# Modulation weights by columns and v slice by slice in the opening, gb of the first group one group later, earlier transpositions and tables

## The chip, the cores and the metric

The kernel runs on the 8 cores of one Trainium2 chip. Each core has five engines that run side by side: PE (TensorE, matrix products), DVE (VectorE), ACT (ScalarE), POOL (GpSimd) and SP (SyncE, which here only issues DMAs). They wait for one another through semaphores, and each works through its own queue in order. Products land in PSUM banks, and a bank is written again only when DVE or ACT has emptied it. The metric is the device time of the slowest core in microseconds (us).

## What is computed

One layer of a hybrid trunk. Every core takes one latent sequence of 2048 tokens and two context sequences of 256.

```python
mod = silu(cond) @ w_ada + b_ada
shift, scale, gate = split(mod, 3)
h = rmsnorm(x, norm_g) * (1 + scale) + shift
u, v, g_a, c_q, c_kv, k_rope, g_b = split_in(h @ w_in)
a_out = chunk_mlp(gelu(u), rmsnorm(gelu(v)), w_s) * silu(g_a)
q = rmsnorm(c_q) @ w_uq            # nope and rope parts
ckv = rmsnorm(c_kv)                # keys and values, with a cache for the latent tokens
attn = softmax(q k') v             # the context reads only itself
y = rmsnorm(x + gate * (concat(a_out, attn * silu(g_b)) @ w_o))
```

## The kernel before, in words

Phase A makes everything up to the queries, keys and gates; phase B is the attention in 160 units and the output rows. Only phase A is touched. It runs over 5 groups of 512 tokens: group 0 is the context, groups 1 to 4 the latent tokens. The order of its steps is one list, `PLAN_A`, written by `group_plan(g)`; each engine walks the whole list and executes its own part of every step, so a place in the list is a place in every queue.

The steps of a group: `xsq` and `xrs` make the row factors of x for the next group (ACT squares, then Ln and Exp; DVE scales x into `xn`). `trk` q transposes `xn` on PE into one of two PSUM banks (`tbank`), and DVE (even q) or ACT (odd q) applies scale and shift into `hT`. `v`, `u`, `ck`, `ga`, `gb` are the products with the five weight blocks. `ckr` normalises c_q, c_kv and the rope key; `vr` normalises v into `vn`, from squares made by POOL. `ctq` and `ctk` transpose, `q` and `qr` make the queries, `wprep` prepares the query weights, `mix` is the 128x128 position mixing. In group 0 `ps` makes the context scores, whose exponentials ACT takes; in group 1 `ppv`, `prs`, `pvu` finish the context attention, which needs `gb` of group 0 (in `p_sgb`).

Product steps take the six banks `banks[0..5]` in rotation (`TB.F`), so a product waits for the evacuation of the one six places ahead of it.

The opening: `mod` kc takes 128 rows of `w_ada` (1 MB, 2048 columns). DVE and POOL cast a half each into `ada_b`, and PE adds 16 products to one PSUM bank. Only after the eighth does `modx` (DVE) have shift and scale, and only then can `hT` of group 0 be made and `v` begin. The input weights are staged in float32 where the `w_ada` pieces lay, and cast by DVE (first half) and ACT (second half). SP issues all loads in one order: x, `w_ada`, then w_in of v, u, ck, ga, the small query weights, the next x tiles, gb.

ACT needs a table for each kind of function: one for Silu, one for Gelu, one for Ln with Exp. The load stands right before the first function that needs it.

## Time and profile before

| what | us |
|---|---|
| median of 3 runs | 591.22 (590.83 to 592.0) |
| profiled execution | 594.73 |
| its span, slowest core (core 0) | 593.1 |
| spans of the eight cores | 589.2 to 593.1 |
| PE busy in the span | 519.8 (88%) |
| DVE, ACT, POOL busy | 405.9, 376.3, 74.0 |

Phase A ends and the first attention unit starts at about 290 us of the span. The profiled execution is 3.5 us above the median of the timed ones, and 1.6 us of it lie outside the span of its slowest core.

### The profile page before, as it was taken

To read this page: it belongs to the slowest core of one execution; us is meant where nothing else is said; L and a number is where in the kernel's file an instruction comes from. 1 tells how busy PE (TensorE), PEld (TensorE's weight loads), DVE (VectorE), ACT (ScalarE), POOL (GpSimd) and SP (SyncE) were. 2 spreads that over 40 slices of the span, in tenths; PEclk is the share of its full clock that TensorE was granted. 3 is DMA by queue.
4 is the path that set the end of the run, shared out by engine and by line. 5 is a ranking of instruction groups with operands and counts; after the bars stand their busy time and mean duration, and the time that the engine had idled before them with its cause. 6 is when DMAs were issued, how large, how long until landed. Compare 5 with 4: busy or idle time off the path is not lost.

```text
span 593.1 us, 11850 instructions; the slowest of 8 cores (589.2 to 593.1 us)
## 1 busy us (share of the span) xinstructions
PE 519.8 (88%) x3722; PEld 255.4 (43%) x3754; DVE 405.9 (68%) x548; ACT 376.3 (63%) x596; POOL 74.0 (12%) x71
## 2 busy tenths in 40 slices
...
DMA  8999974042103100005693216120312222040424
GB/s 226 331 323 336 344 166 142 2 133 36 20 5 138 19 1 1 2 0 73 111 220 131 72 37 212 44 102 2 129 51 73 72 73 72 28 158 30 142 73 178
DMA packets 20058, 63.90 MB, mean 108 GB/s; under 512 B 4512, under 2 KB 5408, under 8 KB 17952
## 3 DMA queue, kind: packets, MB, share of 16 engines
...
## 4 chain that ended last, share of the span: by engine, by line
PE 68%; DVE 9%; issue 7%; ACT 7%; DMA 5%; POOL 2%; SPq 0%; DVEq 0%; ACTq 0%; POOLq 0%
PE p_A L685 14%; PE p_M L685 9%; PE p_A L484 9%; PE p_O L685 8%; PE p_O L484 4%; DMA s_sgb<-w_ada 4%; DVE s_accD L1531 3%; PE p_A L493 2%; PE p_M L537 2%; POOL s_sga L1610 2%; ACT s_PT L1101 2%; DVE s_xn L1190 2%; PE p_A L474 2%; ACT s_hT L959 1%; PE p_O L786 1%
## 5 line engine op out<-in xcount | busy, mean ns | idle before, releaser
L1101 ACT ACTIVATE s_PT<-p_A 128x1024 bf16<-128x1024 f32 x160 | 162.9, 1023 | 60.3 <-PE p_A L686 46.2
L1531 DVE TENSOR_TENSOR s_accD<-s_accD,s_PT 128x1024 f32<-128x1024 f32 x126 | 154.1, 1223 | 9.8 <-DVE s_accD L1527 0.5
L685 PE MATMUL p_A<-s_QpT,s_ckvT 64*128 64x512 bf16 x320 | 117.0, 377 | 3.3 <-ACT s_PT L1101 1.6
L686 PE MATMUL p_A<-s_QpT,s_ckvT 64*128 64x512 bf16 x320 | 117.5, 379 | 0.0
L685 PEld LDWEIGHTS p_A<-s_QpT,s_ckvT 64*128 64x128 bf16 x320 | 29.7, 93 | 60.5 <-issue 50.3
L1264 DVE TENSOR_REDUCE s_ss<-s_sga 128x4 f32<-128x512 f32 x20 | 13.6, 685 | 55.0 <-POOL s_sga L1610 55.0
L685 PE MATMUL p_O<-s_PT,s_ckv_tok 64*128 64x512 bf16 x160 | 48.3, 378 | 0.7 <-DVE s_yres L1500 0.4
L686 PE MATMUL p_O<-s_PT,s_ckv_tok 64*128 64x512 bf16 x160 | 48.4, 379 | 0.0
L686 PE MATMUL p_A<-s_QrR,s_KrT 64*128 64x512 bf16 x128 | 48.3, 377 | 0.0
L685 PE MATMUL p_A<-s_QrR,s_KrT 64*128 64x512 bf16 x128 | 48.1, 376 | 0.0
L685 PE MATMUL p_M<-s_PT,s_ckv_tok 64*128 64x512 bf16 x156 | 46.8, 376 | 0.2
L686 PE MATMUL p_M<-s_PT,s_ckv_tok 64*128 64x512 bf16 x156 | 46.9, 377 | 0.0
L523 PE MATMUL p_A<-s_sc_b,s_hT 128*128 128x2 bf16 x128 | 4.5, 165 | 35.6 <-POOL s_hT L1596 21.1
L1610 POOL TENSOR_TENSOR s_sga<-s_vt 128x512 f32<-128x512 f32 x20 | 22.5, 1127 | 94.9 <-ACT s_vt L974 94.9
L686 PEld LDWEIGHTS p_A<-s_QpT,s_ckvT 64*128 64x128 bf16 x320 | 29.8, 93 | 0.0
L959 ACT ACTIVATE s_hT<-p_M,s_shT,s_g1T 128x512 bf16<-128x512 bf16 x20 | 14.4, 774 | 21.4 <-PE p_M L537 19.9
L484 PE MATMUL p_A<-s_hT,s_w_in_gb 128*128 128x512 bf16 x109 | 26.5, 389 | 0.3 <-issue 0.2
L1615 POOL TENSOR_TENSOR s_vt<-s_vt,s_g_v_bc 128x512 f32<-128x512 f32 x20 | 25.9, 1296 | 2.9
L484 PE MATMUL p_A<-s_hT,s_w_in_ga 128*128 128x512 bf16 x108 | 25.6, 379 | 0.7 <-DVE s_QrU L1312 0.4
L1358 DVE TENSOR_TENSOR s_ut<-s_ut,s_sga 128x512 f32<-128x512 f32 x20 | 13.6, 691 | 17.7 <-ACT s_sga L1010 17.7
L685 PEld LDWEIGHTS p_O<-s_PT,s_ckv_tok 64*128 64x128 bf16 x160 | 15.0, 94 | 17.9 <-issue 2.1
L685 PEld LDWEIGHTS p_M<-s_PT,s_ckv_tok 64*128 64x128 bf16 x156 | 14.5, 93 | 16.4 <-issue 1.3
...
## 6 DMA issues: line engine op xcount, KB each, us to landing
s_xres<-xs SPq DMA_DIRECT2D x15, 512.0 KB, 3.7
ys<-s_yres SPq DMA_DIRECT2D x12, 512.0 KB, 2.7
s_xin<-xs SPq DMA_DIRECT2D x8, 512.0 KB, 5.4
s_wo_st<-w_o SPq DMA_DIRECT2D x8, 512.0 KB, 4.2
s_xin<-xp SPq DMA_DIRECT2D x4, 512.0 KB, 8.9
...
```

The costliest lines, as they stand in the source:

```text
L474: ins = pe.matmul(bank[i][:, 0:n], lhsT=h[:, i * 128:(i + 1) * 128], rhs=w, start=(kc == 0), stop=(kc == 7))
L484: ins = pe.matmul(bank, lhsT=w_in[key][:, kc * 512 + h * 128:kc * 512 + (h + 1) * 128], rhs=hT[g % 2][:, kc * 512:(kc + 1) * 512], start=( ...
L493: ins = pe.matmul(bank[:, 0:n], lhsT=hT[g % 2][:, kc * 512 + t * 128:kc * 512 + (t + 1) * 128], rhs=w_in[key][:, kc * n:(kc + 1) * n], sta ...
L685: pe.matmul(out_lo, lhsT=lhs_lo, rhs=rhs_lo, start=start, stop=stop, skip_group_check=True)
L686: return pe.matmul(out_hi, lhsT=lhs_hi, rhs=rhs_hi, start=start, stop=stop, skip_group_check=True)
L959: ins = act.activation(out=hT[g % 2][:, kc * 512:(kc + 1) * 512], in_=tb[:, (kc % 2) * 512:(kc % 2) * 512 + 512], func=AF.Identity, scale= ...
L1101: act.activation(out=PT[U % NPT][:, :], in_=psA[U % 2][:, :], func=AF.Exp).then_inc(a_exp, 1)
L1264: dve.tensor_reduce(out=ss[:, 60 + 4 * n:64 + 4 * n], in_=sga[t % 2][:, :].rearrange("p (h d) -> p h d", d=128), op=ALU.add, axis=AX.X).th ...
L1358: dve.tensor_tensor(out=ut[:, h * 512:(h + 1) * 512], in0=ut[:, h * 512:(h + 1) * 512], in1=sga[h % 2][:, :], op=ALU.mult).then_inc(v_tg, 1)
L1531: dve.tensor_tensor(out=ad[:, :], in0=ad[:, :], in1=PT[U % NPT][:, :], op=ALU.add).then_inc(v_acc, 1)
L1610: pool.tensor_tensor(out=sga[t % 2][:, :], in0=vt[t][:, :], in1=vt[t][:, :], op=ALU.mult).then_inc(p_sq, 1)
L1615: pool.tensor_tensor(out=vt[t][:, :], in0=vt[t][:, :], in1=g_v_bc[:, :], op=ALU.mult).then_inc(p_vg, 1)
```

## The change

1. `w_ada` is laid out by columns (`w_adam`): step `mod` c now brings 128 shift and 128 scale columns over all 1024 rows. After it `modx` c has shift and scale of feature slice c, `h` c makes that slice of `hT` (DVE or ACT in turn) and `vk` c adds the v products of that slice to four banks. The v weights come in four pieces of 0.5 MB between the `w_ada` pieces and are cast by ACT. Two `trk` steps open the list, the other two follow `vk` 1 and `vk` 3. All four x tiles of group 0 are loaded first.
2. The small query weights are loaded ahead of ga. DVE makes `w_qr` in a new step `wqr` right after `ck` and casts both halves of ga there, ahead of `ckr`. The first two ga products run half by half, `wprep` stands between ga 1 and ga 2, and `vr` ahead of ga.
3. `xrs` 1 stands ahead of `mix` of group 0. `gb` of group 0 leaves the end of group 0 and follows `u` of group 1. DVE's factor multiplication of `prs` moves into `pvu`.
4. In groups 1 to 3 `trk` 0 stands ahead of `q` 3, `trk` 2 ahead of gb 3 and `trk` 3 ahead of `mix` 1.
5. `set_table(f)`, an activation of one column, loads a table ahead of need: Ln after the last v, Gelu after `vr` and (groups 1 to 3) after the last gb, Silu after the last u (Ln there in group 0).

```diff
-        out += [("ckr", 0), ("ga", 0, 0), ("ga", 0, 1), ("ga", 0, 2), ("ga", 0, 3), ("wprep",), ("ctq", 0), ("vr", 0)]
...
-        out += [("xsq", 1, 2), ("xsq", 1, 3), ("q", 0, 3), ("qr", 0, 1)] + [("mix", 0, t) for t in range(4)] + [("xrs", 1)]
+        out += [("wqr",), ("ckr", 0), ("vr", 0), ("ga", 0, 0), ("ga", 0, 1), ("wprep",), ("ga", 0, 2), ("ga", 0, 3)]
+        out += [("ctq", 0), ("xsq", 1, 0), ("xsq", 1, 1), ("ctk", 0), ("q", 0, 0), ("q", 0, 1), ("qr", 0, 0)]
+        out += [("q", 0, 2), ("xsq", 1, 2), ("xsq", 1, 3), ("q", 0, 3), ("qr", 0, 1), ("xrs", 1)]
+        out += [("mix", 0, t) for t in range(4)]
         out += [("ps", p, c, hh) for p in range(2) for c in range(2) for hh in range(2)]
-        out += [("trk", 1, q) for q in range(4)] + [("gb", 0, h) for h in range(4)]
+        out += [("trk", 1, q) for q in range(4)]
...
+    if g == 1:
+        out += [("gb", 0, h) for h in range(4)]
...
-            ("gb", g, 1), ("q", g, 3), ("trk", g + 1, 0), ("gb", g, 2), ("trk", g + 1, 1), ("qr", g, 1),
-            ("gb", g, 3), ("mix", g, 0), ("trk", g + 1, 2), ("mix", g, 1), ("trk", g + 1, 3), ("mix", g, 2),
+            ("gb", g, 1), ("trk", g + 1, 0), ("q", g, 3), ("gb", g, 2), ("trk", g + 1, 1), ("qr", g, 1),
+            ("trk", g + 1, 2), ("gb", g, 3), ("mix", g, 0), ("trk", g + 1, 3), ("mix", g, 1), ("mix", g, 2),
...
+PLAN_A = [("xst", 0), ("trk", 0, 0), ("trk", 0, 1), ("mod", 0)]
+for _c in range(8):
+    if _c < 7:
+        PLAN_A.append(("mod", _c + 1))
+    PLAN_A += [("modx", _c), ("h", _c), ("vk", _c)]
+    if _c in (1, 3):
+        PLAN_A.append(("trk", 0, (_c + 3) // 2))
...
+            def set_table(func):
+
+                if tables[0] > 0:
+                    act.wait_ge(a_tab, tables[0])
+                tables[0] += 1
+                act.activation(out=cv_f[:, 0:1], in_=cv_f[:, 0:1], func=func, scale=0.0, bias=1.0).then_inc(a_tab, 1)
...
                     act.activation(out=dst, in_=fbank(step), func=AF.Silu).then_inc(fdone(step)[0], 1)
+                    if h == 3 and 0 < g < NG - 1:
+                        set_table(AF.Gelu_apprx_tanh)
...
+                    dve.wait_ge(a_prinv, h + 1)
+                    dve.wait_ge(*fdone(("gb", 0, h)))
+                    dve.tensor_tensor(out=prinv[h], in0=prinv[h], in1=p_sgb[:, h * 512:(h + 1) * 512],
+                                      op=ALU.mult).then_inc(v_prs, 1)
...
+            for p in range(4):
+                load_ada(2 * p)
+                load_ada(2 * p + 1)
+                load_wv(p)
```

Three places in the queues. First PE from the end of group 0 on, before (`L537` is `trk` 1, `L484` gb, `L493` v and `L660` `ppv` of group 1):

```order
L537 MATMUL p_M<-s_ident_b,s_xn 128x128 x32
L484 MATMUL p_A<-s_hT,s_w_in_gb 128x512 x24
L484 MATMUL p_O<-s_hT,s_w_in_gb 128x512 x8
L493 MATMUL p_O<-s_w_in_v,s_hT 128x512 x8
L493 MATMUL p_A<-s_w_in_v,s_hT 128x512 x8
L660 MATMUL p_A<-s_QpT,s_ckv_tok 128x256 x12
L660 MATMUL p_O<-s_QpT,s_ckv_tok 128x256 x4
```

and now (`L577` is `trk`, `L520` v, `L702` `ppv`):

```order
L577 MATMUL p_M<-s_ident_b,s_xn 128x128 x32
L520 MATMUL p_A<-s_w_in_v,s_hT 128x512 x16
L702 MATMUL p_A<-s_QpT,s_ckv_tok 128x256 x4
L702 MATMUL p_O<-s_QpT,s_ckv_tok 128x256 x8
L702 MATMUL p_A<-s_QpT,s_ckv_tok 128x256 x4
L520 MATMUL p_A<-s_w_in_v,s_hT 128x512 x16
```

The 32 gb products (`x24` and `x8`) no longer stand between the transpositions and the v products of group 1. DVE at the same place, before (`L1381` is `qr`, `L1424` `mix`, `L1190` `xrs`, `L1226` the `trk` evacuation):

```order
L1381 CAST s_QrU<-p_A 128x512
L1424 TENSOR_TENSOR s_p_aout<-p_A,s_ut 128x4x128 x3
L1424 TENSOR_TENSOR s_p_aout<-p_O,s_ut 128x4x128
L1173 CAST s_w_in_gb<-s_aout 128x2048
L1190 TENSOR_SCALAR s_xn<-s_xin,s_rst 128x1024 x2
L1190 TENSOR_SCALAR s_xn<-s_QrR,s_rst 128x1024 x2
L1226 TENSOR_SCALAR s_hT<-p_M,s_g1T,s_shT 128x512 x4
```

and now (`L1444` is `qr`, `L1250` `xrs`, `L1487` `mix`, `L1294` `trk`):

```order
L1444 CAST s_QrU<-p_A 128x512
L1250 TENSOR_SCALAR s_xn<-s_xin,s_rst 128x1024 x2
L1250 TENSOR_SCALAR s_xn<-s_QrR,s_rst 128x1024 x2
L1487 TENSOR_TENSOR s_p_aout<-p_A,s_ut 128x4x128 x3
L1487 TENSOR_TENSOR s_p_aout<-p_O,s_ut 128x4x128
L1236 CAST s_w_in_gb<-s_aout 128x2048
L1294 TENSOR_SCALAR s_hT<-p_M,s_g1T,s_shT 128x512 x4
```

The scaling of x moved ahead of the four `mix` evacuations. Second, DVE in group 1 from `vr` on, before (`L1342` is `vr`, `L1364` the factor multiplication, `L1358` ga, `L1353` and `L1354` `ctk`, `L1440` `pvu`, `L1374` q):

```order
L1342 TENSOR_TENSOR s_vn<-s_vt,s_rst 128x512 x4
L1364 TENSOR_TENSOR s_sgb<-s_sgb,s_p_sgb 128x512 x4
L1358 TENSOR_TENSOR s_ut<-s_ut,s_sga 128x512
L1353 COPY s_ckvT<-p_M 128x512
L1354 COPY s_KrT<-p_M 128x512
L1358 TENSOR_TENSOR s_ut<-s_ut,s_sga 128x512
L1440 TENSOR_TENSOR s_p_sgb<-p_A,s_sgb 128x512
L1440 TENSOR_TENSOR s_p_sgb<-p_O,s_sgb 128x512 x2
L1440 TENSOR_TENSOR s_p_sgb<-p_A,s_sgb 128x512
L1358 TENSOR_TENSOR s_ut<-s_ut,s_sga 128x512
L1374 CAST s_QpT<-p_A 128x512
```

and now (`L1411` is `vr`, `L1427` ga, `L1503` the multiplication, `L1507` `pvu`):

```order
L1411 TENSOR_TENSOR s_vn<-s_vt,s_rst 128x512 x4
L1427 TENSOR_TENSOR s_ut<-s_ut,s_sga 128x512
L1422 COPY s_ckvT<-p_M 128x512
L1423 COPY s_KrT<-p_M 128x512
L1427 TENSOR_TENSOR s_ut<-s_ut,s_sga 128x512
L1503 TENSOR_TENSOR s_sgb<-s_sgb,s_p_sgb 128x512
L1507 TENSOR_TENSOR s_p_sgb<-p_A,s_sgb 128x512
L1503 TENSOR_TENSOR s_sgb<-s_sgb,s_p_sgb 128x512
L1507 TENSOR_TENSOR s_p_sgb<-p_O,s_sgb 128x512
L1503 TENSOR_TENSOR s_sgb<-s_sgb,s_p_sgb 128x512
L1507 TENSOR_TENSOR s_p_sgb<-p_O,s_sgb 128x512
L1503 TENSOR_TENSOR s_sgb<-s_sgb,s_p_sgb 128x512
```

The four multiplications moved behind the second ga step, one ahead of each `pvu`. Third, ACT at the boundary of groups 1 and 2, before (`L1023` is gb, `L959` `trk`, `L1051` `qr`, `L974` v, `L943` `xsq`):

```order
L1023 ACTIVATE s_sgb<-p_O 128x512
L959 ACTIVATE s_hT<-p_M,s_shT,s_g1T 128x512 x2
L1051 ACTIVATE s_QrU<-p_A 128x512
L1023 ACTIVATE s_sgb<-p_A 128x512
L959 ACTIVATE s_hT<-p_M,s_shT,s_g1T 128x512 x2
L974 ACTIVATE s_vt<-p_A 128x512 x2
L943 ACTIVATE s_xn,s_ss<-s_xin 128x1024
```

and now (`L1084` is gb, `L1018` `trk`, `L1114` `qr`, `L959` the one-column activation, `L1029` v, `L1004` `xsq`):

```order
L1084 ACTIVATE s_sgb<-p_O 128x512
L1018 ACTIVATE s_hT<-p_M,s_shT,s_g1T 128x512 x2
L1114 ACTIVATE s_QrU<-p_A 128x512
L1084 ACTIVATE s_sgb<-p_A 128x512
L959 ACTIVATE s_cv_f<-s_cv_f 128x1
L1018 ACTIVATE s_hT<-p_M,s_shT,s_g1T 128x512 x2
L1029 ACTIVATE s_vt<-p_A 128x512 x2
L1004 ACTIVATE s_xn,s_ss<-s_xin 128x1024
```

The one-column activation with the Gelu table now stands between the last gb and the last `trk` evacuation.

## Rows read from the trace of the kernel before

**Rows 1.** Cores: span and mean granted TensorE clock of the slowest.
```profile
core 0: 593.1 us, clock 0.983
```

**Rows 2.** Page, section 2: share of 16 DMA engines in 40 equal slices.
```profile
DMA  8999974042103100005693216120312222040424
```

**Rows 3.** Timeline, core 0, the opening: start us, us, engine line op tiles xcount [idle].
```profile
37.87 1.57 POOL L1596 CAST s_hT<-s_sgb 128x1024 bf16<-128x1024 f32 x1 [1.26 <-DMA s_sgb<-w_ada]
...
41.20 3.08 SPq L1706 DMA_DIRECT2D s_KrT<-w_uqnT  x1
...
46.87 4.90 PE L474 MATMUL p_A<-s_w_in_v,s_hT 128*128 128x512 bf16 x11 [2.23 <-ACT s_hT L959]
...
65.50 3.76 DVE L1173 CAST s_w_in_ga<-s_sgb 128x2048 bf16<-128x2048 f32 x2
```

**Rows 4.** DMA issues of the opening: KB each, median us from issue to landing.
```profile
s_KrT<-w_uqnT SPq DMA_DIRECT2D x1, 512.0 KB, 25.3
```

**Rows 5.** Windows, core 0: PE, PEld, DVE, ACT, POOL busy, PEclk, DMA share, GB/s.
```profile
60.00:70.00 10.00, 9.91 (x44) 4.58 (x44) 5.74 (x5) 5.16 (x13) 8.90 (x7) 0.86 0.99 345
```

**Rows 6.** Timeline, from the first ckr work of DVE to the q products.
```profile
73.62 0.48 DVE L1305 TENSOR_SCALAR s_cqn<-p_A,s_rst 128x256 bf16<-128x256 f32 x1 [4.36 <-ACT s_rst L914]
...
77.83 1.29 DVE L1358 TENSOR_TENSOR s_ut<-s_ut,s_sga 128x512 f32<-128x512 f32 x2
...
80.74 1.28 ACT L912 ACT_TABLE_LOAD   x1
...
83.43 2.49 DVE L1342 TENSOR_TENSOR s_vn<-s_vt,s_rst 128x512 bf16<-128x512 f32 x4
...
84.14 1.49 PE L602 MATMUL p_A<-s_cqnT,s_w_qp 128*128 128x512 bf16 x3 [4.55 <-DVE s_w_qp L1249]
```

**Rows 7.** Timeline, end of group 0 to the first v product of group 1.
```profile
93.38 1.41 DVE L1190 TENSOR_SCALAR s_xn<-s_xin,s_rst 128x1024 bf16<-128x1024 f32 x2
...
95.67 1.98 ACT L922 ACTIVATE s_w_in_gb<-s_aout 128x2048 bf16<-128x2048 f32 x1
...
101.03 1.45 ACT L959 ACTIVATE s_hT<-p_M,s_shT,s_g1T 128x512 bf16<-128x512 bf16 x2 [1.25 <-PE p_M L537]
...
101.16 2.13 PE L484 MATMUL p_A<-s_hT,s_w_in_gb 128*128 128x512 bf16 x5 [0.22 <-issue]
...
108.74 1.89 PE L493 MATMUL p_O<-s_w_in_v,s_hT 128*128 128x512 bf16 x8
```

**Rows 8.** Timeline, group 1.
```profile
128.17 2.16 PE L668 MATMUL p_A<-s_aout,s_ones_f 128*128 128x512 f32 x4 [2.84 <-DVE s_rk L1326]
...
134.05 2.50 DVE L1364 TENSOR_TENSOR s_sgb<-s_sgb,s_p_sgb 128x512 f32<-128x512 f32 x4
...
144.01 1.28 DVE L1440 TENSOR_TENSOR s_p_sgb<-p_O,s_sgb 128x512 bf16<-128x512 f32 x2
...
144.44 0.60 PE L602 MATMUL p_A<-s_cqnT,s_w_qp 128*128 128x512 bf16 x2
```

**Rows 9.** Timeline, boundary of groups 1 and 2.
```profile
157.42 0.61 PE L537 MATMUL p_M<-s_ident_b,s_xn 128*128 128x128 bf16 x8
...
159.35 1.45 ACT L959 ACTIVATE s_hT<-p_M,s_shT,s_g1T 128x512 bf16<-128x512 bf16 x2 [1.46 <-PE p_O L501]
...
161.05 5.34 PE L493 MATMUL p_A<-s_w_in_v,s_hT 128*128 128x512 bf16 x24 [1.25 <-ACT s_hT L959]
...
163.07 1.28 ACT L974 ACT_TABLE_LOAD   x1 [2.27 <-PE p_A L493]
...
165.34 1.06 ACT L943 ACTIVATE s_xn<-s_xin 128x1024 bf16<-128x1024 f32 x1
```

**Rows 10.** Timeline, the later wait inside groups 2 and 4.
```profile
174.21 1.92 DVE L1190 TENSOR_SCALAR s_xn<-s_xin,s_rst 128x1024 bf16<-128x1024 f32 x2
...
178.51 1.89 PE L484 MATMUL p_O<-s_hT,s_w_in_u 128*128 128x512 bf16 x8 [0.89 <-DVE s_rk L1326]
...
267.20 1.89 PE L484 MATMUL p_A<-s_hT,s_w_in_u 128*128 128x512 bf16 x8 [0.70 <-DVE s_rk L1326]
```

More of the change, by code:

```diff
@@ L402, in x_tile @@
         def x_tile(n):
+            if n in (2, 3):
+                return xfirst[n % 2]
             if n < 6:
@@ L421, in blk, with h_done @@
             return 3 if g == 0 else g - 1
+        def h_done(kc):
+            if kc % 2 == 1:
+                return tdone(("trk", 0, kc // 2))
+            return (v_h if kc % 4 == 0 else a_h), kc // 4 + 1
         def cast_done(key, half):
+            if key == "v":
+                return a_wv, 4
             if (key, half) in CAST_V:
```

261 lines of the change are left out of this document (147 added, 114 removed).

## The prediction

> **What bounds the kernel now.** I read four views, in this order. The cores first [rows 1]: core 0 sets the time, at a mean granted clock of 0.983, and the others end up to 3.9 us sooner. The DMA row of the page next [rows 2], whose first eight slices (15 us each) say that the opening is full of transfers: 8 or 9 tenths busy for the first four slices (to about 60 us), falling after that. So the time at which a weight lands is set by the bytes ahead of it, and a new order of work can't hurry the sum of them. Then the timeline, where PE's own idle gaps are listed. PE starts its first v product at 46.87 [rows 3], is idle 4.55 us before the q products at 84.14 [rows 6], and afterwards only loses 2.84 us in group 1 [rows 8], then 1.25 us at the start of group 2 and 0.89 us inside it [rows 9, 10]. Groups 3 and 4 repeat the last two gaps with 0.97 at their starts and 0.90 and 0.70 inside. After 130 us phase A is PE with little air in it, so a product step that enters there costs its whole length. Phase B is untouched.
>
> **The opening.** Before, the last `w_ada` piece is cast at 37.87 and v starts at 46.87. DMA moves 345 GB/s in a full stretch [rows 5], that is 3.0 us for 1 MB. Now 1.5 MB of v weights come ahead of the last `w_ada` piece: 37.87 + 4.5 = 42.4. Cast (1.57), 16 products, slice, last v slice give about 48 us for the end of v, where it was 56. That is a gain of 8 us, but not for the path. u, ck and ga wait for their bytes, and ga lies behind 1 MB more than before (`w_qr`, `w_uqn` and `w_uk` now go first). `w_uqnT` was issued at 41.20 and landed 25.3 us later [rows 3, 4], at 66.5; ga's second half lay 0.5 MB ahead, 65.0. It now lands at 68.0. DVE casts it (half of 3.76 [rows 3], 1.9) by 69.9, and only then comes `ckr`, since the casts stand ahead of it in DVE's queue. Before, `ckr` began at 73.62, released by ck's squares; those are now done by about 68.5, so the cast is later. From there DVE works without a gap: `ckr` 77.83 - 73.62 = 4.2, `vr` 2.5, two ga multiplications 1.3, two query weights at 0.7 each 1.4 [rows 6]. That is 9.4, to 79.3, and the q products start at 79.9 where they started at 84.14: a lead of 4.2 us. The `w_qr` work (1.8) lies ahead of the cast, in time in which DVE waits for it.
>
> **What the lead is worth at the end of group 0.** ACT has, after `ctq` (79.5), four squares of x at 1.06 [rows 9], two q copies at 0.6 (an estimate, half of a square's columns), and a table load of 1.28: `vr` used to bring in Ln ahead of `xrs` [rows 6], now it stands ahead of ga, and ga's Silu throws it out. So `xrs` is done at about 87.7. DVE scales x (2 x 1.41 [rows 7], 2.8) until 90.6 and only then empties the four `mix` banks (0.62 each, by the like multiplications in [rows 8]) until 93.1. The scores `ps` wait for those banks by the rotation: the third and fourth for `mix` 0 and 1, the fifth and sixth for `mix` 2 and 3. The last exponential ends near 96.2, ACT's gb cast (1.98) near 98.2, its first `trk` evacuation near 99.6, transposition and the second (1.45) near 101.8. Before, that evacuation ended at 101.03 + 1.45 = 102.5 [rows 7]. Of 4.2 us only 0.7 are left. The bounds: 4.2 if ACT keeps pace with PE, or 1 us lost if the scores come later still. I take the worked value, since ACT and DVE are both full from 84 to 98.
>
> **gb of group 0.** Before it runs from 101.16 to 108.74 [rows 7]. It hides the last evacuation (1.3 us of the 7.6); the other 6.2 lie on PE's path. Now v of group 1 starts at 102.0, 6.7 sooner. In group 1 the 32 products cost, at 5.34 / 24 = 0.22 us each [rows 9], 6.9 us, behind u, where PE has no gap: its 2.84 us [rows 8] lie ahead of u, and are made by DVE (sums, scaling of x, `ckr`), which gb 0 doesn't touch. So -6.7 + 6.9 = **+0.2**. The move fills no hole. On ACT, Gelu loaded after `vr` is thrown out by `prs` (Ln) and loaded again, 2.6 us more on ACT ahead of u; PE's banks leave room for that, so I take 0.
>
> **A slower clock at the first v of group 1.** gb 0 used to be where PE ran after the sparse end of group 0: its first five products took 0.43 us each, half of the full rate [rows 7], which is the 1.2 GHz level. v's first eleven in the opening took 0.45 [rows 3], after 38 us with little work. Now v of group 1 meets it, after 13 us in which PE waits for scores and evacuations. Eight products at 0.43 instead of 0.22 make v 0 later by 1.7 us, and the chain v, Gelu, POOL's square, DVE, u starts from there. Bounds 0 (full clock) and 2.4 (eleven). I take **+1.5**.
>
> **pvu.** The four multiplications took 2.50 us on DVE at 134.05 [rows 8], in the open. Now they lie between the evacuations of four `pvu` banks. q 1 (144.44) waits for the first of these banks and ga 3, which follows it by 0.4, for the second; DVE had emptied the first when it began the next two at 144.01, the second 0.6 later, just in time. They come 0.6 and 1.25 us later, and the last 2.5. PE would lose 0.35, then 0.8: **+1.2**. Bounds 0 and 2.5.
>
> **trk and tables in groups 1 to 3.** One `trk` (8 transpositions, 0.61 with the end of the last [rows 9], some 0.45 from start to start) leaves the stretch after the last gb. ACT's last evacuation can't profit: the load of Gelu (1.28 and 0.2 for its activation) now stands between the last gb and it, so it begins 2.2 us after gb's end as before. v of the next group starts 0.45 later against the work, three times: **+1.35**. In return Gelu's load no longer stands ahead of the first v activation (163.07 [rows 9]). But the second v product was ready only when that load had ended, so ACT's squares for `xrs` don't move, and DVE's scaling (174.21 [rows 10]) can start only as ACT ends. The gaps of 0.89, 0.90 and 0.70 inside groups 2 to 4 [rows 10] are the most that can go: I take 0.85, 0.85, 0.70, **-2.4**. Bounds 0 and 4.3 (the whole wait of 1.43 us from the end of v 0's product to its Gelu, three times).
>
> The Trainium skill ("ScalarE: Activation LUTs", What ACT_TABLE_LOAD costs) says that a switch costs a drain of 1380 ns besides the 1283 ns of the load, 2.66 us in all. The trace agrees with the 1.28 [rows 9]; the products of v 0 end near 162.9 and the Gelu follows the load directly, so no second part is seen there. By the page the three hidden loads would give up to 8.0 instead of 2.4, and the sum would be -3.8, or 587.4.
>
> **Sum.** +0.2 + 1.5 + 1.2 + 1.35 - 2.4 = +1.85, rounded 1.8. The span of 593.1 becomes 594.9 and the profiled execution 594.73 becomes 596.5. The timed runs are 3.5 below the profiled one; on their median, 591.22 + 1.8 = **593.0**.
>
> **Rivals.**
> A, faster: the lead of 4.2 us survives to the first v of group 1. The place is ACT between 80 and 98; it decides whether `xrs` is done before PE has ended q. If PE runs those products at full clock, x is scaled sooner and the scores flow. Price 3.5: 591.22 + 1.8 - 3.5 = 589.5. For it: the lead itself is set by bytes and DVE's queue, both sure. Against: the scaling and the load newly stand ahead of the `mix` banks. 0.25.
> B, the same: no slow clock at v of group 1, 591.5. Against it is the 0.43 of gb's first products. 0.12.
> C, the same: each of the three loads frees its whole 1.43, so -4.3 for -2.4, 591.1. Against: ACT's squares are tied to the second v product. 0.07. The page's rule would make this case still faster; it is part of this chance.
> D, slower: the gaps inside the groups stay because ACT and DVE, not Gelu, end them: +2.4, 595.4. For it: ACT is busy without a break from the first Gelu to `xrs`, and the loads of Ln and Gelu are moved, not dropped. 0.18.
> Forecast, 0.38: 593.0, with 591.6 to 594.4 its own range.
>
> **Numbers.** A change of 0.2%, 1.2 us, is about what a measurement of this kernel can tell from none, so faster means below 590.0 and slower above 592.4. Faster: most of A and a little of C, 0.22, and lower ends of the terms together 0.05, 0.27. Same: rest of A, B, most of C and the low end of the forecast, 0.28. Slower: the forecast and D, 0.45. The range goes from 588.5 (A with a bound term at its low end) to 596.0 (D, and the clock at its bound).
>
> **What would show each step.** v of group 0 done near 48; ga's cast done near 70 and the q products at 80; a table load just ahead of `xrs` near 87; `mix` evacuated after x is scaled; the first v of group 1 near 102 with products of 0.43; gb 0 as 32 products behind u with no gap ahead; PE idle before q 1 of group 1; a gap of about 1.7 at the starts of groups 2 to 4 and none inside them. q products later than 82, or v of group 1 sooner than 100, would make the prediction wrong.

## The result, and the profile after

| | before | after |
|---|---|---|
| median of the timed runs | 591.61 us (590.83 to 592.66) | 605.47 us |
| ratio of the times | | 1.0217, interval 1.0184 to 1.0251 |
| profiled execution, and its span | 594.73, 593.1 us | 604.47, 602.9 us |
| slowest core | core 0 | core 4 |

The changed kernel is slower, by 2.2% or 12.8 us by the ratio. The median of 605.47 includes one execution of 624.52 us in which two cores show a lower granted clock (0.917 and 0.936) and take 622 to 623 us; the ratio leaves it out and takes the other four, 603.3 to 606.47. The two profiled executions differ by less, 9.7 us, since the one of the kernel before is 3.1 us above the median of its timed ones.

The forecast was 593.0 with a range of 588.5 to 596.0, so the prediction was wrong. Slower was the likeliest of its three outcomes (0.45), but the size was far out.

The list of cores, to be laid beside [rows 1]: span and mean granted clock.

```profile
core 0: 596.5 us, clock 0.984
core 1: 601.4 us, clock 0.976
core 2: 599.9 us, clock 0.966
core 3: 599.8 us, clock 0.975
core 4: 602.9 us, clock 0.968
core 5: 599.6 us, clock 0.975
core 6: 600.2 us, clock 0.981
core 7: 599.3 us, clock 0.968
```

Core 0, the one that the prediction was worked out on, grew by 3.4 us only. It is now the quickest. The other cores grew by 8.0 to 13.7 and set the time. So one core's timeline can't tell the whole; I took the same milestones from all eight timelines (starts on PE, us from the start of the span; S is the first product of the attention):

| mean of 8 cores | q, group 0 | trk 1 | v 1 | u 1 | ga 1 | v 2 | v 3 | v 4 | S |
|---|---|---|---|---|---|---|---|---|---|
| before | 82.8 | 94.9 | 106.3 | 128.3 | 135.8 | 159.3 | 204.5 | 248.2 | 287.2 |
| after | 82.1 | 98.0 | 105.3 | 129.3 | 144.1 | 169.8 | 214.8 | 258.4 | 296.6 |
| difference | -0.7 | +3.1 | -1.0 | +1.0 | +8.3 | +10.5 | +10.3 | +10.2 | +9.4 |

| | q 0 by core, 0 to 7 | v 1 by core, 0 to 7 |
|---|---|---|
| before | 84.1 82.4 82.1 82.9 81.7 83.4 83.7 82.3 | 108.7 104.2 104.0 105.7 105.8 108.3 107.0 106.5 |
| after | 80.5 84.2 82.3 81.5 83.2 81.2 82.7 81.0 | 103.9 106.7 105.2 104.7 107.0 104.8 106.0 103.9 |

The whole loss is there at v of group 2, and most of it comes between u and ga of group 1, where gb 0 now stands. It should have been paid back at v 1, which is only 1.0 sooner. In the kernel before, core 0 was the latest of all at q and at v 1. What core 0 gained there (3.6 and 4.8 us), the mean core did not.

The share of the DMA engines, section 2 of the page, for [rows 2]:

```profile
DMA  7999972161014010001797214220221222051424
```

The opening is as full of transfers as it was, for the same time: the same bytes in another order. (The prediction's text counts one full slice too few in [rows 2]; it is about 75 us, not 60, in both kernels. No term was taken from it.) The timeline of core 0 there, for [rows 3] and [rows 6] (start us, us, engine line op tiles, count, idle time and what ended it):

```profile
49.67 0.63 PE L564 MATMUL p_O<-s_w_in_v,s_hT 128*128 128x512 bf16 x1
...
69.69 1.23 DVE L1236 CAST s_w_in_ga<-s_sgb 128x2048 bf16<-128x2048 f32 x1 [2.67 <-DMA s_sgb<-w_in_ga]
70.83 0.48 DVE L1374 TENSOR_SCALAR s_cqn<-p_A,s_rst 128x256 bf16<-128x256 f32 x1
...
75.04 2.48 DVE L1411 TENSOR_TENSOR s_vn<-s_vt,s_rst 128x512 bf16<-128x512 f32 x4
...
80.47 1.02 PE L644 MATMUL p_A<-s_cqnT,s_w_qp 128*128 128x512 bf16 x3 [2.29 <-ACT s_cqnT L1094]
```

v of group 0 is done at 50.3, where it was about 56, and the chain from the ga cast to q runs as it was worked out, 0.6 us late. On core 4 the ga half lands later still, and the chain with it:

```profile
72.36 1.23 DVE L1236 CAST s_w_in_ga<-s_sgb 128x2048 bf16<-128x2048 f32 x1 [1.24 <-DMA s_sgb<-w_in_ga]
...
83.15 1.87 PE L644 MATMUL p_A<-s_cqnT,s_w_qp 128*128 128x512 bf16 x4 [2.30 <-ACT s_cqnT L1094]
...
89.54 1.28 ACT L963 ACT_TABLE_LOAD   x1
...
91.44 1.42 DVE L1250 TENSOR_SCALAR s_xn<-s_xin,s_rst 128x1024 bf16<-128x1024 f32 x2 [2.90 <-ACT s_rst L965]
...
95.53 0.80 PE L682 MATMUL p_A<-s_QpT,s_ckvT 128*128 128x256 bf16 x3 [5.18 <-DVE s_p_aout L1487]
```

The last three lines are the end of group 0: ScalarE loads Ln, DVE waits 2.90 for it with the four `mix` banks queued behind the scaling, and PE waits 5.18 for those banks in the middle of the scores (4.59 to 5.18 on the eight cores). In the kernel before, the longest such wait on core 4 is 0.52:

```profile
87.78 0.38 PE L640 MATMUL p_O<-s_QpT,s_ckvT 128*128 128x256 bf16 x2 [0.52 <-DVE s_p_aout L1424]
```

Then core 0 up to the first v of group 1, for [rows 7]:

```profile
97.14 1.91 ACT L973 ACTIVATE s_w_in_gb<-s_aout 128x2048 bf16<-128x2048 f32 x1
...
100.54 1.01 PE L577 MATMUL p_M<-s_ident_b,s_xn 128*128 128x128 bf16 x8 [1.98 <-ACT s_hT L1018]
...
101.65 1.45 ACT L1018 ACTIVATE s_hT<-p_M,s_shT,s_g1T 128x512 bf16<-128x512 bf16 x2 [1.25 <-PE p_M L577]
...
103.88 4.67 PE L520 MATMUL p_A<-s_w_in_v,s_hT 128*128 128x512 bf16 x15 [2.33 <-ACT s_hT L1018]
```

ScalarE's cast of gb stands ahead of its first evacuation, so PE waits 1.98 before the last `trk` and 2.33 before v. The v products are slow: 4.67 us for 15, where eight took 1.89 before; the first six start 0.43 us apart, where the full rate is 0.22. Group 1, for [rows 8]:

```profile
124.37 1.10 PE L710 MATMUL p_A<-s_aout,s_ones_f 128*128 128x512 f32 x2 [2.85 <-DVE s_rk L1395]
...
133.26 1.89 PE L511 MATMUL p_A<-s_hT,s_w_in_gb 128*128 128x512 bf16 x8
134.98 3.62 PE L511 MATMUL p_O<-s_hT,s_w_in_gb 128*128 128x512 bf16 x15
138.44 1.89 PE L511 MATMUL p_A<-s_hT,s_w_in_gb 128*128 128x512 bf16 x8
...
147.87 0.59 PE L644 MATMUL p_A<-s_cqnT,s_w_qp 128*128 128x512 bf16 x2 [0.17 <-issue]
149.15 1.89 PE L511 MATMUL p_O<-s_hT,s_w_in_ga 128*128 128x512 bf16 x8 [0.69 <-DVE s_p_sgb L1507]
...
151.94 0.59 PE L659 MATMUL p_A<-s_cqnT,s_w_qr 128*128 128x512 bf16 x2 [0.47 <-DVE s_p_sgb L1507]
```

gb 0 costs its whole 6.9 us with no gap ahead or behind, while 2.85 us of idle time stand a few steps before it. The starts of the later groups, for [rows 9] and [rows 10]:

```profile
163.27 1.28 ACT L959 ACT_TABLE_LOAD   x1
164.57 0.20 ACT L959 ACTIVATE s_cv_f<-s_cv_f 128x1 f32<-128x1 f32 x1
164.68 1.43 ACT L1018 ACTIVATE s_hT<-p_M,s_shT,s_g1T 128x512 bf16<-128x512 bf16 x2
...
166.36 5.34 PE L520 MATMUL p_A<-s_w_in_v,s_hT 128*128 128x512 bf16 x24 [1.65 <-ACT s_hT L1018]
...
189.93 0.22 PE L633 MATMUL p_M<-s_ident_b,s_ckv_tok 128*128 128x128 bf16 x1 [0.76 <-DVE s_KrT L1327]
...
211.47 1.89 PE L520 MATMUL p_A<-s_w_in_v,s_hT 128*128 128x512 bf16 x8 [1.85 <-ACT s_hT L1018]
```

The load of Gelu ahead of the last evacuation makes the gap at the start 1.65 to 1.85 (1.25 and 0.97 before). Of the waits inside the groups only one of 0.76 in group 2 is left. It was there before too, and the prediction's list of gaps had left it out:

```profile
185.50 0.22 PE L591 MATMUL p_M<-s_ident_b,s_ckv_tok 128*128 128x128 bf16 x1 [0.76 <-DVE s_KrT L1256]
```

### The profile page after: what moved, and what is told of

The parts are those of the page before. It is cut to its first block, busy times and chain, and to the rows that moved or that the text cites. A ratio compares the mean times of both kernels' runs of the same rounds, so it can differ in the third digit from the quotient of the medians.

```text
span 602.9 us, 11967 instructions; the slowest of 8 cores (596.5 to 602.9 us)
## 1 busy us (share of the span) xinstructions
PE 529.2 (88%) x3754; PEld 255.7 (42%) x3754; DVE 409.6 (68%) x559; ACT 380.5 (63%) x613; POOL 73.9 (12%) x71
## 4 chain that ended last, share of the span: by engine, by line
PE 68%; DMA 9%; DVE 7%; issue 6%; ACT 6%; SPq 2%; POOL 1%; DVEq 0%; ACTq 0%; POOLq 0%
PE p_A L727 14%; PE p_A L511 9%; PE p_M L727 9%; PE p_O L727 9%; DMA s_aout<-w_adam 6%; PE p_O L511 5%; PE p_A L520 5%; DMA s_sgb<-w_in_ga 3%; PE p_O L520 2%; DVE s_accD L1598 2%; ACT s_PT L1164 2%; PE p_O L828 1%; PE p_A L728 1%; ACT s_hT L1018 1%; PE p_M L828 1%
## 5 line engine op out<-in xcount | busy, mean ns | idle before, releaser
L1164 ACT ACTIVATE s_PT<-p_A 128x1024 bf16<-128x1024 f32 x160 | 163.2, 1024 | 59.5 <-PE p_A L728 47.8
L1338 DVE TENSOR_REDUCE s_ss<-s_sga 128x4 f32<-128x512 f32 x20 | 13.6, 683 | 40.5 <-POOL s_sga L1677 40.5
L1427 DVE TENSOR_TENSOR s_ut<-s_ut,s_sga 128x512 f32<-128x512 f32 x20 | 13.6, 688 | 29.0 <-ACT s_sga L1071 28.8
L1677 POOL TENSOR_TENSOR s_sga<-s_vt 128x512 f32<-128x512 f32 x20 | 23.5, 1175 | 78.5 <-ACT s_vt L1029 78.5
L577 PE MATMUL p_M<-s_ident_b,s_xn 128*128 128x128 bf16 x160 | 13.6, 238 | 22.0 <-DVE s_xn L1244 19.1
L520 PE MATMUL p_A<-s_w_in_v,s_hT 128*128 128x512 bf16 x96 | 23.3, 399 | 5.2 <-ACT s_hT L1018 5.2
L511 PE MATMUL p_A<-s_hT,s_w_in_gb 128*128 128x512 bf16 x104 | 24.6, 379 | 0.0
L511 PE MATMUL p_A<-s_hT,s_w_in_ga 128*128 128x512 bf16 x96 | 22.7, 379 | 0.0
L577 PEld LDWEIGHTS p_M<-s_ident_b,s_xn 128*128 128x128 bf16 x160 | 11.6, 108 | 25.9 <-issue 23.7
## 6 DMA issues: line engine op xcount, KB each, us to landing
s_QrU<-w_adam SPq DMA_DIRECT2D x2, 1024.0 KB, 17.1
```

The lines of the kernel that those rows point to most:

```text
L511: ins = pe.matmul(bank, lhsT=w_in[key][:, kc * 512 + h * 128:kc * 512 + (h + 1) * 128], rhs=hT[g % 2][:, kc * 512:(kc + 1) * 512], start=( ...
L520: ins = pe.matmul(bank[:, 0:n], lhsT=hT[g % 2][:, kc * 512 + t * 128:kc * 512 + (t + 1) * 128], rhs=w_in[key][:, kc * n:(kc + 1) * n], sta ...
L577: ins = pe.transpose(tb[:, o:o + 128], xn[t][:, kc * 128:(kc + 1) * 128], ident_b[:])
L1164: act.activation(out=PT[U % NPT][:, :], in_=psA[U % 2][:, :], func=AF.Exp).then_inc(a_exp, 1)
L1338: dve.tensor_reduce(out=ss[:, 60 + 4 * n:64 + 4 * n], in_=sga[t % 2][:, :].rearrange("p (h d) -> p h d", d=128), op=ALU.add, axis=AX.X).th ...
L1427: dve.tensor_tensor(out=ut[:, h * 512:(h + 1) * 512], in0=ut[:, h * 512:(h + 1) * 512], in1=sga[h % 2][:, :], op=ALU.mult).then_inc(v_tg, 1)
```

## The experiments

Two theories on the 9.4 us. **END**: the end of group 0 and the place of gb 0, that is, the x scaling and table load ahead of the `mix` banks, and 32 products in a stretch where PE has no idle time. **OPEN**: the opening itself, whose bytes and casts now come in another order. In the fences of this section the columns are those of the timeline. Ratios are to the kernel before, run on the same chip. The changed kernel was not run again beside the experiments, so a gain against it is the difference of two ratios. Times "on the mean core" come from one profiled execution of each kernel. In the diffs comments are added, and `...` stands for what is left out.

**e1: gb 0 back at the end of group 0**, its multiplications back in `prs`; all else as changed.

```diff
-        out += [("trk", 1, q) for q in range(4)]
+        out += [("trk", 1, q) for q in range(4)] + [("gb", 0, h) for h in range(4)]
```

> The changed kernel with gb of group 0 back at the end of group 0 and its factor multiplications back in prs. Theory END (the time is lost at the end of group 0 and in group 1: h of group 1 comes late, gb 0 costs its 7.2 us behind u, pvu waits 1.3, v starts at the low clock): gb 0 fills the 2 us of PE waiting before the first v and brings the clock up, pvu loses its wait, so about 6 us of the 13.9 come back, 599.5. Theory OPEN (the new opening itself costs, its loads land later): at most 3 us come back, 602.5 or more. The first v of group 1 would stand near 111, group 2 would start near 166.

Measured: 1.0113 (1.0073 to 1.0152), a gain of 1.0%, as theory END has it. The scores still wait, here on core 4:

```profile
96.54 1.01 PE L680 MATMUL p_A<-s_QpT,s_ckvT 128*128 128x256 bf16 x4 [4.83 <-DVE s_p_aout L1492]
```

**e2: xrs of group 1 back behind the mix steps**, gb 0 as changed.

```diff
-out += [("q", 0, 2), ..., ("qr", 0, 1), ("xrs", 1)]
-out += [("mix", 0, t) for t in range(4)]
+out += [("q", 0, 2), ..., ("qr", 0, 1)]
+out += [("mix", 0, t) for t in range(4)] + [("xrs", 1)]
```

> The changed kernel with one edit: the scaling of x for group 1 (xrs) behind the four mix steps again. Theory END: the 4.8 to 5.2 us that PE waits for the mix evacuations before the third score product go, the exponentials end 3 to 5 us sooner, v of group 1 starts 3 us sooner and the time is 601 to 603. Theory OPEN: x is scaled later instead, v of group 1 starts where it did, 605.5.

Measured: 1.0091 (1.0067 to 1.0116), a gain of 1.25%. On the mean core v of group 1 starts at 100.8 (105.3 as changed).

**e3: both undone**, so that the new opening and the new groups are left.

```diff
-out += [("q", 0, 2), ..., ("qr", 0, 1), ("xrs", 1)]
-out += [("mix", 0, t) for t in range(4)]
+out += [("q", 0, 2), ..., ("qr", 0, 1)]
+out += [("mix", 0, t) for t in range(4)] + [("xrs", 1)]
...
-        out += [("trk", 1, q) for q in range(4)]
+        out += [("trk", 1, q) for q in range(4)] + [("gb", 0, h) for h in range(4)]
```

> The changed kernel with both edits undone: gb of group 0 at its end, multiplications in prs, and xrs behind mix. What is left is the new opening, the order of ga, wprep and vr in group 0, the earlier transpositions and the tables. Theory END: 592 to 595, since the remaining parts are near zero. Theory OPEN: 599 or more.

Measured: 1.0013 (0.9991 to 1.0036). END holds: these two edits make up 2.0 of the 2.2%. With xrs in its old place, the price of moving gb 0 can be read between e2 and e3 on the mean core: v 1 5.7 us sooner (100.8 for 106.5), u 1 4.5 sooner (124.5, 129.0), ga 1 3.1 later (139.5, 136.4), v 2 4.9 later (165.3, 160.4).

**e4: the kernel before with only the new order of trk and the early table loads.**

```diff
-            ("gb", g, 1), ("q", g, 3), ("trk", g + 1, 0), ("gb", g, 2), ("trk", g + 1, 1), ("qr", g, 1),
-            ("gb", g, 3), ("mix", g, 0), ("trk", g + 1, 2), ("mix", g, 1), ("trk", g + 1, 3), ("mix", g, 2),
+            ("gb", g, 1), ("trk", g + 1, 0), ("q", g, 3), ("gb", g, 2), ("trk", g + 1, 1), ("qr", g, 1),
+            ("trk", g + 1, 2), ("gb", g, 3), ("mix", g, 0), ("trk", g + 1, 3), ("mix", g, 1), ("mix", g, 2),
```

> The kernel before with the earlier transpositions and the table loads of groups 1 to 4 alone. Both theories: the wait at the start of each group grows from 1.0 to 1.8 us and the one inside it (0.9) goes; the last group gains 0.9. 590.5 to 591.5, that is 0 to 1 us faster than before.

Measured: 0.9978 (0.9951 to 1.0004), about a fifth of a per cent, which the interval doesn't tell from nothing. With e3 it prices the opening and the new order in group 0: 1.0013 over 0.9978 is 0.35% slower, and the intervals overlap. That v of group 0 is done 6 us sooner pays nothing.

**e5: ScalarE's part of xrs 1 stays ahead of mix, DVE's scaling goes behind it.**

```diff
+                    if g == 0 and t == 3:      # behind the last mix evacuation
+                        scale_x(("xrs", 1))    # was at xrs 1, ahead of mix
                         cast("gb")
```

> The changed kernel with one thing different: DVE scales x for group 1 behind its four mix evacuations; ScalarE's part of xrs 1 (the table load and the two activations) stays ahead of the mix steps. Theory DVE: the 4.8 us for which PE waits before the second half of the scores is DVE's queue, the scaling of x standing in front of the mix banks. Then this edit alone gives what moving all of xrs 1 gave: a ratio near 1.009 to the kernel before, the wait of 4.8 under 1.5, v of group 1 near 101 on the mean core. Theory ACT: the wait is ScalarE's, whose table load and two activations stand ahead of the last two q copies, which every score waits for. Then the wait stays over 3 and the ratio above 1.017.

Measured: 1.0084 (1.0046 to 1.0123); v of group 1 at 99.5 on the mean core. Core 0:

```profile
91.14 0.38 PE L682 MATMUL p_A<-s_QpT,s_ckvT 128*128 128x256 bf16 x2
...
92.71 1.05 PE L577 MATMUL p_M<-s_ident_b,s_xn 128*128 128x128 bf16 x16 [0.86 <-DVE s_xn L1244]
```

The scores are over at 91.9 with no wait in them (at most 0.44 on the other cores). The theory DVE holds: four instructions of scaling in the wrong place in DVE's queue cost as much as the whole step did. They take 2.7 us themselves, and with them the banks wait for what the scaling waits for, ScalarE's factors (2.3 to 3.1 us in the changed kernel). The table load ahead of the last q copies costs nothing that shows by itself: from q to v of group 1 e5 takes 17.0 us on the mean core, and e2, which moves the load too, 17.1.

**e6: the four multiplications in pvu cut to 16 columns.**

```diff
-dve.tensor_tensor(out=prinv[h], in0=prinv[h], in1=p_sgb[:, h * 512:(h + 1) * 512], ...
+dve.tensor_tensor(out=prinv[h][:, 0:16], in0=prinv[h][:, 0:16], in1=p_sgb[:, h * 512:h * 512 + 16], ...
```

> The changed kernel, but each of the four multiplications by gb 0 that were moved into pvu covers 16 of its 512 columns (so that part of the output isn't computed). It prices the pvu term of the prediction, 1.2 us with bounds of 0 and 2.5. If the term is right, PE's waits in pvu and ahead of q 1 (0.17, 0.70 and 0.47 us in the changed kernel) go and the time falls by 0.1 to 0.2 percent, a ratio of 1.019 to 1.020 to the kernel before. If the rival is right, that DVE is behind there for other reasons (scaling, vr), nothing changes.

The timed runs scattered too much (603.12 to 640.14 us) for a ratio. In the profile all three waits of `pvu` are gone (0.17, 0.69 and 0.47, together 1.3 us), and from u 1 to v 2 the mean core needs 39.0 us for 40.5: the term is 1.3 to 1.5, worked out as 1.2.

**e7: nine idle-time products**, three ahead of the last trk and six ahead of v of group 1.

```diff
+            def fill(n):
+                bank = open_f(("v", 1, 0))
+                for _ in range(n):
+                    pe.matmul(bank, lhsT=hT[0][:, 0:128], rhs=w_in["v"][:, 0:512], start=True, stop=True)
```

> The changed kernel with nine idle-time products on PE, whose results are overwritten: three ahead of the last trk of group 1 and six behind it, ahead of v of group 1. They fill PE's waits of 2.0 and 2.3 us there. The prediction put a low clock at v of group 1 at 1.5 us. If so, v's first products take 0.22 in place of 0.43 us, the stretch from v to u of group 1 shrinks from 24.0 to 22.5 us on the mean core, and the ratio is near 1.019. Rival: the stretch is set by DVE and ScalarE (squares, sums, ckr), and a faster v only lengthens PE's wait ahead of the third prs (2.85): ratio 1.021 to 1.022. If the fillers come late, they cost up to 1 us.

Measured: 1.0166 (1.0118 to 1.0215), against 1.0217 as changed: 3 us by the ratios, whose intervals overlap. On the mean core v of group 1 starts at 105.1 (105.3 as changed), u of group 1 2.0 sooner, v of group 2 and the first attention product 1.6 sooner. Windows of core 0 from 100 to 110 us (PE, PEld, DVE, ACT, POOL busy, granted clock, DMA share, GB/s), first as changed, then with the fillers:

```profile
100.00:110.00 10.00, 7.13 (x38) 4.15 (x40) 0.00 (x0) 4.87 (x8) 0.88 (x1) 0.68 0.32 107
```

```profile
100.00:110.00 10.00, 8.11 (x56) 4.58 (x56) 0.99 (x2) 6.87 (x10) 0.95 (x1) 1.00 0.31 107
```

The granted clock is 1.00 for 0.68, and v starts at full rate (the window of this line ends at 106 us):

```profile
104.87 1.46 PE L520 MATMUL p_A<-s_w_in_v,s_hT 128*128 128x512 bf16 x6 [0.50 <-ACT s_hT L1027]
```

Its first six products start 0.22 us apart, where they started 0.43 apart. The clock term is real, and at 1.6 to 2.0 was sized about right (1.5).

**e8: the kernel before with e4's edits, and the whole xrs of groups 2 to 4 behind vr of the group ahead.** It asks whether the same mistake, scaling in front of bank evacuations, makes the waits in the kernel before too.

```diff
-        out += [("xsq", g + 1, 3), ("xrs", g + 1)]
-    out += [("ck", g, 1), ("ck", g, 2), ("ck", g, 3), ("ckr", g), ("vr", g)]
+        out.append(("xsq", g + 1, 3))
+    out += [("ck", g, 1), ("ck", g, 2), ("ck", g, 3), ("ckr", g), ("vr", g)]
+    if nxt:
+        out.append(("xrs", g + 1))
```

> The kernel before with the new order of trk and tables in groups 1 to 3 (ratio 0.998 in an earlier run) and, new, xrs of groups 2 to 4 behind vr of the group ahead in place of before ck 1. It asks whether the step that cost most in the changed kernel, DVE scaling x ahead of bank evacuations that PE waits for, also makes the waits that the kernel before has inside its groups: 2.84 us ahead of the third prs in group 1 and 0.7 to 0.9 in groups 2 to 4, all ended by ckr, which stands behind the scaling. If so, these waits go and the ratio is 0.991 to 0.994. Rival: DVE's total work sets them and they come back at pvu, at mix, or at trk, which then waits for x: 0.998 or more.

Measured: 1.0018 (0.9993 to 1.0043): by the ratio the rival. But the timeline shows a gain and a loss. On the mean core v to u of group 1 takes 19.8 us, where it took 22.0 in the kernel before and in e4; v 2 to v 3 takes 47.4, where e4 took 45.0. In group 2, core 4:

```profile
170.72 1.28 ACT L919 ACT_TABLE_LOAD   x1
...
172.24 1.28 ACT L923 ACT_TABLE_LOAD   x1
...
174.06 1.28 ACT L994 ACT_TABLE_LOAD   x1
```

```profile
181.26 0.22 PE L593 MATMUL p_M<-s_ident_b,s_ckv_tok 128*128 128x128 bf16 x1 [2.93 <-DVE s_KrT L1275]
```

Gelu is loaded, thrown out by the Ln of xrs, and loaded again; and the scaling now stands ahead of a copy that PE waits for, 2.93 us where it was 0.76. e9 takes both away.

**e9: the kernel before, only DVE's scaling later**: behind vr in group 1, behind ctk in groups 2 and 3.

```diff
     out += [("ck", g, 1), ("ck", g, 2), ("ck", g, 3), ("ckr", g), ("vr", g)]
+    if g == 1:
+        out.append(("xsc", g + 1))      # DVE alone: x times its factors
...
     out += [("ctq", g), ("ga", g, 0), ("ctk", g), ("ga", g, 1)]
+    if nxt and g > 1:
+        out.append(("xsc", g + 1))
```

> The kernel before, with one thing changed in groups 1 to 3: DVE scales x for the next group later (in group 1 behind vr, in groups 2 and 3 behind the copies of ctk); ScalarE's part of xrs stays where it was. An earlier run moved both parts and lost 2.4 us in group 2, where two table loads were added and the scaling stood ahead of a copy for which PE waited 2.9. Theory: the scaling ahead of ckr is what PE waits for inside the groups. Then group 1 from v to u takes 20 us for 22, groups 2 and 3 are 0.7 to 0.9 shorter each, and the ratio to the kernel before is 0.993 to 0.995. Rival: the waits only move (to pvu, to trk, which needs the scaled x): 0.998 to 1.002.

Measured: 0.9918 (0.9891 to 0.9946). On the mean core v to u of group 1 takes 20.1 us for 22.0, groups 2 and 3 take 44.0 and 42.7 for 45.1 and 43.7. Core 2:

```profile
126.15 2.15 PE L672 MATMUL p_A<-s_aout,s_ones_f 128*128 128x512 f32 x4 [1.49 <-DVE s_rk L1330]
...
159.02 5.34 PE L497 MATMUL p_A<-s_w_in_v,s_hT 128*128 128x512 bf16 x24 [1.25 <-ACT s_hT L963]
...
202.97 1.89 PE L497 MATMUL p_A<-s_w_in_v,s_hT 128*128 128x512 bf16 x8 [0.97 <-ACT s_hT L963]
```

The wait of 2.84 of [rows 8] (the same on core 2 in the kernel before) is 1.49, those of [rows 10] in groups 2 and 3 are gone, and the gaps at the starts of the groups are as they were, 1.25 and 0.97. In group 4, whose order is unchanged, the 0.70 stays.

**e10: e9 with e4's edits, without the load of Gelu behind the last Silu of a group.** Against e9 with all of e4's edits:

```diff
-                    if h == 3 and 0 < g < NG - 1:
-                        set_table(AF.Gelu_apprx_tanh)
```

> The run before this one plus the changed kernel's order of trk and its early loads of Ln, Gelu ahead of u and Silu, without its load of Gelu behind the last Silu of a group, which stands ahead of the last trk evacuation. Theory: that load made the gap at the starts of groups 2 to 4 in the changed kernel 1.7 us where it was 1.25; without it the sooner trk shortens the gap to 0.8 or less, and the ratio is 0.002 to 0.003 under that of the run before this one. Rival: the load comes back ahead of the first Gelu, the chain behind v gets longer by the same 1.3 us, and the two are equal.

Measured: 0.9890 (0.9868 to 0.9912): the fastest of all, 1.1% faster than the kernel before and 3.2% faster than the changed one. Against e9 the intervals overlap, but from v of group 1 to the first attention product the mean core takes 1.9 us less. Groups 2 and 3 take 43.7 and 42.4 us, and the gap at their starts is halved (core 2):

```profile
156.03 5.34 PE L497 MATMUL p_A<-s_w_in_v,s_hT 128*128 128x512 bf16 x23 [0.54 <-ACT s_hT L972]
...
199.76 1.89 PE L497 MATMUL p_A<-s_w_in_v,s_hT 128*128 128x512 bf16 x8 [0.53 <-ACT s_hT L972]
```

The sooner `trk` is worth something, once no table load stands between it and the evacuation: the shorter gaps at the three starts (0.7, 0.4 and 0.4) make up most of the 1.9. The early loads that e10 keeps were not tried alone.

**e11: e9 with q of group 0 made sooner in the old opening.**

```diff
-        out += [("ckr", 0), ("ga", 0, 0), ("ga", 0, 1), ("ga", 0, 2), ("ga", 0, 3), ("wprep",), ("ctq", 0), ("vr", 0)]
+        out += [("wqr",), ("ckr", 0), ("ga", 0, 0), ("ga", 0, 1), ("wprep",), ("ga", 0, 2), ("ctq", 0), ("ga", 0, 3), ("vr", 0)]
```

> The kernel with DVE's scaling late, plus a new order at the q products of group 0 in the old opening: DVE makes w_qr ahead of ckr, in time in which it waits for ScalarE; wprep stands ahead of the last two ga products, ctq between them. By the rows of before DVE then ends w_qp near 78.4 where it was 81.4, so q starts 2.5 to 3 us sooner. The question is the one that decided the prediction: what is a lead at q worth at v of group 1. Theory: here, where ScalarE loads no table and DVE scales nothing ahead of the scores, 1.5 to 2.5 us of it arrive, a ratio 0.003 to 0.004 under that of the run with the scaling late alone. Rival: the lead dies between q and h of group 1 as it did in the changed kernel, and the two are equal.

Measured: 0.9945 (0.9924 to 0.9965), against 0.9918 for e9. On the mean core q starts at 79.5, 2.8 us sooner than in e9 (82.3), and v of group 1 at 106.2, 1.0 later. DVE and PE of core 2:

```profile
71.00 0.17 DVE L1238 TENSOR_SCALAR s_tmp<-s_qng 128x2 f32<-128x2 f32 x1 [2.27 <-DMA s_ckv_tok<-w_uqr]
...
82.25 2.50 DVE L1347 TENSOR_TENSOR s_vn<-s_vt,s_rst 128x512 bf16<-128x512 f32 x4 [1.21 <-ACT s_rst L918]
```

```profile
85.14 0.38 PE L503 MATMUL p_A<-s_b_s,s_ones_b 128*128 128x512 bf16 x1 [2.60 <-DVE s_vn L1347]
```

What PE gains at q it waits for at `mix`. Its `vn` doesn't come sooner: DVE starts it at 82.0 on the mean core, as in e9 (81.9). `ckr` starts no sooner either (71.9 for 71.7), since the new step in front of it waits 2.27 us for `w_uqr` to land, and `vr` waits 1.21 for ScalarE's factors. After the longer wait gb 0 runs at a lower clock on five of the eight cores (granted 0.85 to 0.90 over 100 to 108 us; in e9 seven cores have 1.00), which goes with the 1.0 lost.

So e11 says that a lead of PE alone is worth nothing. It doesn't price a lead that all engines have. In the changed kernel v of group 1 follows q by 22.5 to 23.8 us on every core, so a core that is 3.7 us sooner at q is 2.8 sooner at v 1.

**e12: the changed kernel mended**: e5, the late scaling of e9, and gb 0 in group 1 behind ck and ahead of `prs`.

```diff
-    if g == 1:
-        out += [("gb", 0, h) for h in range(4)]      # behind u
...
     out += [("ck", g, 1), ("ck", g, 2), ("ck", g, 3), ("ckr", g), ("vr", g)]
+    if g == 1:
+        out += [("gb", 0, h) for h in range(4)]      # ahead of prs
```

> The changed kernel with three things mended: DVE scales x for group 1 behind the mix evacuations, scales x for the later groups late, and gb 0 stands in group 1 behind ck, ahead of prs, with its multiplications in prs as in the kernel before. Theory: gb 0 then fills PE's wait inside prs, the pvu waits go, so that from the 1.0084 of the run with the scaling behind mix some 1.2 (pvu) and 2.8 (prs) and 1.6 us (groups) come off: a ratio of 0.998 to 1.000. Rival: with gb 0's evacuations and two more table loads on ScalarE between ckr and prs, the softmax sums come late and u waits: 1.004 or more.

Measured: 0.9981 (0.9960 to 1.0002), 1% below e5 and level with the kernel before. From v to u of group 1 the mean core takes 27.2 us where e5 took 23.7. That is gb 0 and the late scaling together. The late scaling alone gave 1.9 there in e9, so gb 0 costs about 5.4 in this place (an estimate from e5, e9 and e12), where it cost 6.9 to 7.3 behind u. With all three mended the new opening and the moved gb 0 still earn nothing: e9 and e10, without them, are faster.

## Why the prediction was wrong

On the mean core, against the terms of the sum:

| step | predicted | measured |
|---|---|---|
| v of group 1 against before | -6.7 | -1.0 |
| gb 0 in group 1 (u 1 to ga 1, 7.5 to 14.8) | +6.9 | +7.3 |
| low clock, v 1 to u 1 (22.0 to 24.0) | +1.5 | +2.0 |
| pvu and the start of group 2 (ga 1 to v 2, 23.5 to 25.7) | +1.2 + 0.45 | +2.2 |
| groups 2 and 3 (their starts + 0.9, waits - 1.7) | -0.8 | -0.3 |
| group 4 | -0.7 | -0.8 |
| sum | +1.8 | +9.4 |

Another 1.3 us, for which the sum had no term, come on top: the slowest core now lies 3.0 us behind the mean at S, where it lay 1.7 behind. From S to its end it takes 0.9 us less (303.3 for 304.2). Together that is the 9.8 us between the two spans.

**The step that failed** is "v of group 1 starts 6.7 sooner", 5.7 of the 7.6 us between the two sums. These are its three parts, measured on the mean core (the prediction counts the loss up to the last `trk` evacuation, the timelines here up to the first transposition):

| part of the step | predicted | measured |
|---|---|---|
| lead at q | 4.2 | 0.7 |
| lost from q to the first `trk` | 3.5 | 3.8 |
| freed from `trk` to v | 6.2 | 4.1 |

First, "a lead of 4.2 us" at q. It was measured from the timeline of core 0, which was the latest of the eight (84.1, the mean is 82.8), and was set against a worked 79.9. Core 0 did get 3.6 of it, the mean core 0.7, and four cores start q later than 82, which the prediction had named as a sign against it. The worked time of the second ga half was too early: 68.0, where DVE's cast of it starts at 69.69 on core 0 and at 71.1 on the mean core (66.9 before). So `ckr` starts at 72.43 where it started at 72.55, and the lead ends there. That it is "set by bytes and DVE's queue, both sure" was not so. The other runs say the same: with the old opening (before, e4, e8, e9, e10) the mean core starts q at 81.8 to 83.3, with the new one (the changed kernel and its seven variants) at 82.1 to 84.5. No lead shows.

Second, "of 4.2 us only 0.7 are left". The place and the size of this loss were right, and on core 0 the chain was right in its order: xrs done 87.7 worked out and 87.3 found, scaling until 90.6 and 90.1, `mix` empty 93.1 and 92.6, last exponential 96.2 and 97.2, gb cast until 98.2 and 99.0, h 101.8 and 103.1. (The durations listed for ScalarE add up to 86.2, not 87.7; the trace has small reads and activations between them besides.) But it was set against a lead that only one core had. From q to the first `trk` it takes 15.9 us where it took 12.1, and e5 shows that DVE's scaling ahead of the `mix` banks is all of it: with the scaling behind them it takes 10.3, and v of group 1 starts at 99.5, 6.8 sooner than before. So the 6.7 was there to be had on the mean core, but only without the new place of `xrs`.

Third, the 6.2 us that gb 0 was said to leave free at the end of group 0. From `trk` to v it takes 7.3 us for 11.4, so 4.1 came free. With gb gone, PE waits in the open for ScalarE's last two evacuations (1.98 and 2.33 on core 0), where "hides the last evacuation" had counted one.

**What was right.** gb 0 behind u fills no hole and costs its length. The low clock at v (e7, 1.6 to 2.0 for 1.5). The pvu waits (e6, 1.3 to 1.5 for 1.2). The gap of 1.7 at the starts of the groups, and that the waits of 0.7 to 0.9 inside go. But the two about cancel: 0.3 us less in groups 2 and 3 together, where 0.8 was forecast, and e4's ratio of 0.9978 says the same.

The Trainium skill ("ScalarE: Activation LUTs", What ACT_TABLE_LOAD costs) has 2.66 us for a switch, by which, as an estimate, the three hidden loads could have given up to 8.0 us. The trace agrees with its part for the load (163.27, 1.28 us) and shows no second part: the activation behind it starts 0.02 us after its end, and groups 2 and 3 got 0.1 us shorter each.

**The rivals.** A, that the lead survives, was given 0.25. The mean core had no such lead, and A's condition, `xrs` done before PE has ended q, did not come: the scaling starts at 87.4 on core 0, 3.1 us after DVE had nothing else to do. B, no slow clock, did not come. C, a whole 1.43 us freed three times, did not come: groups 2 to 4 are 1.1 us shorter together. D, gaps that stay inside the groups, did not come. The outcome beyond 596, that moving gb 0 costs 6.9 us in group 1 and finds nothing ahead of it, was no rival at all, though the sum stood on the difference of two large numbers, -6.7 and +6.9, the first of them the end of a long chain of worked times. Its bounds (4.2 kept, or 1 us lost) were those of the lead and not of the difference.

Still open: how much of the 0.35% between e3 and e4 is the opening, and why DVE's cast of the second ga half starts up to 4.4 us apart on different cores (69.07 to 73.42; 66.09 to 68.07 before).
